# Level products of two chunked recurrences on the 32 columns that a level changes

## The chip, the cores and the metric

The kernel runs on one core of a Trainium2 chip. TensorE (PE) multiplies, VectorE (DVE) and ScalarE (ACT) read PSUM and write SBUF, GpSimd (POOL) works on SBUF alone, SyncE (SP) issues most DMAs. The metric is the time of one launch on the device, in microseconds (us), lower is better. TensorE's clock has two levels here, 2.4 and 1.2 GHz; the profile calls them a granted clock of 1.00 and 0.50.

## The reference, cut to what matters

The whole is a first block (two layers of sparse and latent attention with a feed-forward part) and a second block (two bidirectional recurrences side by side, then a mixture of experts). The change touches only the two recurrences. Both work on chunks of 64 tokens, and each needs for every head and chunk the inverse of a 64x64 triangular matrix with ones on the diagonal. In the gated delta rule that is

```python
lower = jnp.where(strict, jnp.einsum('...id,...jd->...ij', k_beta, k) * decay, 0.0)
a_mat = jnp.eye(CHUNK, dtype=jnp.float32) + lower
sol = lax.linalg.triangular_solve(a_mat, rhs, left_side=True, lower=True, unit_diagonal=True)
```

The other recurrence is written as a scan over tokens, S_t = S_{t-1} (diag(w_t) + a_t b_t^T) + v_t k_t^T, and the kernel brings it into the same chunked form with a triangular system of its own. There are 8 heads of 64 columns in that one (the first recurrence below, `chain_unit`), 4 heads of 128 in the gated delta rule (the second, `inverse` and `recur`), two directions each, and everything is float32.

## The kernel before, in words

A program is written once and run for each engine; `pe_after`, `dve_after`, `act_after` and `pool_after` (L433 and on) emit one step for their engine behind the marks that they are given, and return a mark. `together` steps generators in turn, so the order of the yields is the order of the work in every engine's queue. Each engine takes its own queue in order.

**The inverse by levels.** X is the inverse of the block diagonal so far, Xt its transpose, Mt the transposed system. Level 0 makes pairs of rows right by a mask (`lv0T`). Each of the levels 1 to 5 joins blocks of 2^level rows: the system product M X, a mask (`lv1` to `lv5`, constants of 64 columns for each direction) that keeps what this level needs, giving Y, and the inverse product X Y, the new X; a 32x32-block transpose on DVE then gives the new Xt. The last level makes Xt alone, from Y and Xt.

**First recurrence** (`chain_unit`, L1483). Four steps n = 0 to 3, and in each two chains, one for each direction d. A chain has 8 heads q and 2 chunks c_, a chunk in each half of the partitions. A level product is `in_chunk` (L1509): 16 products of 64x64 by 64x64, each in the partition half of its chunk, the 8 heads beside one another in one PSUM bank (`full[0]`). DVE applies the mask (L1552), ACT copies X out (by `copy_act`, L429), DVE transposes (`turn_blocks`, L431). The value product (L1545) writes the other bank, `full[1]`, and ACT copies it to `av`. Y shares its room with `ak`, the masked key products. Beside the chains run the preparations of the next step (`prep_unit`: L1700 and L1702, the latter with 3 moving columns, L1733, L1756 on PE; L1684 to L1745 on DVE).

**Second recurrence** (`inverse`, L2233). Two pairs of units, n = 0, 1 and then n = 2, 3; a unit has both directions and 4 heads, so again 8 heads q (`in_chunks`, L2157), its mask in L2286. Beside it run the transposes of the keys and values (L2176, L2177), the spreading of the gates (L2199) and `recur` (L2336 to L2400), which moves the state and uses each unit's inverse.

A matmul on float32 leaves two records in the trace, each with its weight load (PEld). So one call of `in_chunk` or `in_chunks` is 32 records.

Of the kernel before, what the change touches and what calls it, by code (L numbers as in the profile page):

```python
# [14 lines left out]
ALU = mybir.AluOpType  # L15
# [5 lines left out]
P = 128  # L21
# [26 lines left out]
RH = 8  # L48
N_EXP = 32
CH = 64  # L50
# [26 lines left out]
def offsets(parts):  # L77
    out, at = {}, 0
    for name, n in parts:
# [12 lines left out]
K2A = offsets([("shift", P), ("shift_n", P), ("shift_p", P), ("eye", CH)]  # L92
              + [(f"{n}{d}", w) for d in range(2) for n, w in (
                  ("cum", P), ("cumx", P), ("col3", 3), ("strictT", CH), ("nstrictT", CH), ("inclT", CH),
                  ("lv0T", CH), ("lv1", CH), ("lv2", CH), ("lv3", CH), ("lv4", CH), ("lv5", CH))])
K2 = offsets([("reset16", T2 * P), ("reset4", T2 * P // 16), ("last0", P), ("last1", P)])


# [9 lines left out]
def constants():  # L108
# [4 lines left out]
    half = ROPE // 2  # L113
# [9 lines left out]
    n = np.abs(rel)  # L123
# [10 lines left out]
    def put_a(name, a):  # L134
        k2a[:, K2A[name]:K2A[name] + a.shape[1]] = a
# [9 lines left out]
    for d in range(2):  # L145
        before = (s < t) if d == 0 else (s > t)
        same = s // CH == t // CH
        ps, pt = s % CH, t % CH
        early = (ps < CH // 2) if d == 0 else (ps >= CH // 2)
        incl = (before | (s == t)) & same  # L150
        put_a(f"cum{d}", 1.0 * incl - 1.0 * (early & same))
        put_a(f"cumx{d}", 1.0 * (before & same) - 1.0 * (early & same))
        c3 = np.zeros((P, 3))
        chunk, first = s[:, 0] // CH, d
        c3[:, 0] = (chunk == first) & early[:, 0]
        c3[:, 1] = ((chunk == first) & ~early[:, 0]) | ((chunk != first) & early[:, 0])
# [12 lines left out]
    put_a("eye", 1.0 * (i == j))  # L169
    k3 = np.zeros((P, K3["all"]), np.float32)  # L170
# [45 lines left out]
def build(nc, stream, experts_in, experts_out, cols, rows, k1, k2, lora, x_in, ctx_in, rel_bias, out):  # L216
    sizes = slab_sizes()
    starts = np.concatenate([[0], np.cumsum(sizes)]).tolist()
    with ExitStack() as ctx:
# [48 lines left out]
        def program(PE=None, DVE=None, ACT=None, POOL=None, SP=None):  # L268
# [264 lines left out]
            def k2a(name, n=P, at=0):  # L533
                return kc2[:, K2A[name] + at:K2A[name] + at + n]
# [940 lines left out]
            half = [slice(0, CH), slice(CH, P)]  # L1475
            QUADS = ((0, 0), (1, 1), (0, 1), (1, 0))
            by8 = lambda a: a.unsqueeze(1).to_broadcast([P, RH, CH])
            eye = k2a("eye", CH)
            exp_scale = math.exp(-0.5)

# [2 lines left out]
            def chain_unit(n, d):  # L1483
# [22 lines left out]
                                      start=True, stop=True)  # L1506
                    return last

                def in_chunk(o, A, B):  # L1509
                    for q in range(RH):  # L1510
                        for c_ in range(2):
                            last = mm(o[half[c_], q, :], A[half[c_], q, :], B[half[c_], q, :], start=True, stop=True)  # L1512
                    return last

                def key_products():
                    last = by_position(0, kT, aT)
# [21 lines left out]
                m_x = dve_after(turned_masks, p)  # L1538
                yield

                def key_values():
# [601 lines left out]
            by_d = kc2[:, K2A["cum0"]:K2A["all"]].rearrange("p (d n) -> p d n", d=2)  # L2143
# [3 lines left out]
            def both_ways(name):  # L2147
                at = K2A[f"{name}0"] - K2A["cum0"]
                return by_d[:, :, at:at + CH].unsqueeze(2).to_broadcast([P, 2, 4, CH])

            def tile_of(n, d):
                return 2 * (n // 2) + (n % 2 if d == 0 else 1 - n % 2)
# [80 lines left out]
            def inverse(n):  # L2233
# [2 lines left out]
                A, B = [bank[2 * (n % 2) + i].rearrange("p (q n) -> p q n", n=CH) for i in range(2)]  # L2236
                X, Mt, Xt, Y, EB, E = [rooms[n][:, i, :, :] for i in range(6)]
                units = units_of(n)

                if not late:  # L2240
                    p = pe_after(lambda: spread_rows(units, (A, gcr), (B, btr)),
# [26 lines left out]
                    lambda: nc.gpsimd.tensor_tensor(eight(EB), eight(EB), eight(Y), ALU.mult), m_beta, g_masks)  # L2268
                yield

                def turned_system():
# [7 lines left out]
                    dve_after(lambda: tt(E, B, E, ALU.mult), p)  # L2279
                yield  # L2280
                a_x = a_xt = m_turned
                for level in range(1, LEVELS):
                    if level > 1:
                        yield
                    p = pe_after(lambda: in_chunks(A, Mt, X), a_x, m_turned)
                    m_y = dve_after(lambda: tt(eight(Y), eight(A), both_ways(f"lv{level}"), ALU.mult), p)  # L2286
                    yield
                    if level < LEVELS - 1:
                        p = pe_after(lambda: in_chunks(A, Xt, Y), m_y, a_xt)
                        a_x = act_after(lambda: copy_act(X, A), p)  # L2290
                        a_xt = dve_after(lambda: turn_blocks(Xt, X), a_x)
                    else:
                        while n + 2 in (2, 3) and n + 2 not in decayed:
                            yield
                        p = pe_after(lambda: in_chunks(B, Y, Xt), m_y, a_xt, *decayed.get(n + 2, ()))

                def scaled():
                    link(tt(Y, B, wide64(beta_of[:, n, :, :]), ALU.mult))
# [862 lines left out]
```

How the kernel before makes its waits and increments, by code:

```python
            def link(ins):  # L274
                if DVE:
                    links["dve"] += 1
                    ins.then_inc(dve_link, 1)
                    DVE.wait_ge(dve_link, links["dve"])
                if ACT:
                    links["act"] += 1
                    ins.then_inc(act_link, 1)
                    ACT.wait_ge(act_link, links["act"])
                if POOL:
                    links["pool"] += 1
                    ins.then_inc(pool_link, 1)
                    POOL.wait_ge(pool_link, links["pool"])
# [1 line left out]
            def settle(eng):  # L289
                for name in ("pe", "dve", "act", "pool"):
                    if c.of(name):
                        eng.wait_ge(done[name], c.of(name))
                if c.sp:
                    eng.wait_ge(loaded, 16 * c.sp)
# [1 line left out]
            def take(b):  # L297
                if PE and bank_free[b]:
                    PE.wait_ge(done[bank_free[b][0]], bank_free[b][1])
                return bank[b]
# [27 lines left out]
            def load_expert(g, mark=None):  # L329
# [4 lines left out]
                full = expert_full[slot_of[g]] if w < N_EXP else extra_full[3 * ((w - N_EXP) // 2) + g % 3]  # L334
                slot = expert_slots[slot_of[g]]
                if w < N_EXP:
                    if SP:
                        if mark:
                            SP.wait_ge(done[mark[0]], mark[1])
                        if g % 3 < 2:
                            e = w + g % 3
# [2464 lines left out]
            def late_weights():  # L2806
                if DVE:
                    DVE.wait_ge(zero_rows, 32)
```

## Time and profile before

| | us |
|---|---|
| three runs | 2027.99, 2029.21, 2038.1 |
| median | 2029.21 |
| the profiled execution, its span | 2038.1 |
| with what lies around its span | 2039.94 |

| in the profiled execution | busy us | share of the span |
|---|---|---|
| PE | 1927.7 | 95% |
| PE, loads of weights | 1187.2 | 58% |
| DVE | 785.0 | 39% |
| ACT | 455.3 | 22% |
| POOL | 125.5 | 6% |

The first recurrence's level products lie between 1143 and 1352 us, the second's between 1495 and 1585 us. Busy shares are means over stages that are bound in different ways, so what the change is worth has to be read from these two stretches.

### The profile page before, as it was taken

How to read it: one execution, taken by the hardware profiler on the slowest of the kernel's cores; microseconds unless marked ns; L12 is line 12 of the kernel's file. 1: busy time of each engine (PE TensorE's matmuls, PEld its weight loads, DVE VectorE, ACT ScalarE, POOL GpSimd, SP SyncE). 2: the span in 40 equal slices, each digit the busy share in tenths (PEclk: the TensorE clock that was granted, in tenths of full speed). 3: DMA queues.
4: the chain of work that ended last, by engine and by line, in shares of the span. 5: the costliest groups of instructions: out<-in, count | busy, mean ns of one | idle time of the engine just before them, and what ended most of it. 6: DMA issues, size and time to landing. Idle time of an engine off the chain costs nothing.

```text
span 2038.1 us, 32081 instructions
## 1 busy us (share of the span) xinstructions
PE 1927.7 (95%) x13774; PEld 1187.2 (58%) x13774; DVE 785.0 (39%) x1678; ACT 455.3 (22%) x981; POOL 125.5 (6%) x127
## 2 busy tenths in 40 slices
PE   7999999999999999999999898889989998799997
PEld 3545578874445648885544678786579743433332
DVE  1474322220266423331123766556366602521113
ACT  2223321110123423320111332212321200111111
POOL 0001000000000100000000011100021100011111
PEclk9999999999999999999999988898979999799999
DMA  8351335543445236434331000111210045479994
GB/s 308 138 237 65 154 131 222 228 150 123 188 173 218 83 124 265 160 153 165 136 124 47 38 3 3 36 32 42 83 43 3 17 169 238 167 315 421 415 411 190
DMA packets 34381, 316.74 MB, mean 155 GB/s; under 512 B 7245, under 2 KB 9813, under 8 KB 13618
## 3 DMA queue, kind: packets, MB, share of 16 engines
q1 hardware_dynamic: 28770, 310.51, 38.7%
q0 software_dynamic: 5472, 4.20, 0.7%
q8 instruction: 110, 1.80, 0.4%
q14 instruction: 29, 0.24, 0.0%
HBM read 332.43 MB, written 14.77 MB: 170 GB/s over the span
## 4 chain that ended last, share of the span: by engine, by line
PE 84%; DVE 8%; DMA 3%; issue 2%; ACT 2%; SPq 0%; ACTq 0%; POOL 0%; DVEq 0%; POOLq 0%
PE pair L1211 14%; PE pair L828 13%; PE pair L1275 7%; PE pair L2867 5%; PE pair L1327 4%; PE pair L1153 3%; PE pair L1189 3%; PE pair L2438 3%; DMA arena<-experts_in 2%; PE pair L2930 2%; PE pair L1916 2%; PE pair L1512 2%; PE pair L2160 2%; PE pair L2874 2%; PE pair L2566 1%
## 5 line engine op out<-in xcount | busy, mean ns | idle before, releaser
L429 ACT ACTIVATE arena<-pair 128x512 f32<-128x512 f32 (+6 forms) x295 | 146.3, 515 | 742.2 <-PE pair L828 195.5
L1211 PE MATMUL pair<-arena,weight_ring 128*128 128x256 f32 (+1 forms) x1536 | 307.4, 362 | 0.0
L1211 PEld LDWEIGHTS pair<-arena,weight_ring 128*128 128x128 f32 x1536 | 271.2, 190 | 36.8 <-issue 4.3
L828 PE MATMUL pair<-weight_ring,arena 128*128 128x512 f32 (+1 forms) x640 | 270.1, 575 | 3.3 <-DMA weight_ring<-stream 3.3
L828 PEld LDWEIGHTS pair<-weight_ring,arena 128*128 128x128 f32 x640 | 119.7, 191 | 133.7 <-issue 127.4
L1275 PE MATMUL pair<-weight_ring,arena 128*128 128x512 f32 x352 | 151.6, 592 | 0.0
L1248 DVE SCALAR_TENSOR_TENSOR arena<-pair,columns,arena 128x255 f32<-128x255 f32 (+1 forms) x176 | 76.7, 477 | 188.1 <-ACT arena L1239 186.6
L1275 PEld LDWEIGHTS pair<-weight_ring,arena 128*128 128x128 f32 x352 | 66.8, 190 | 82.9 <-issue 82.8
L2867 PE MATMUL pair<-arena 128*64 128x512 f32 x276 | 95.4, 618 | 5.2 <-DMA arena<-experts_in 5.2
L2942 DVE TENSOR_TENSOR arena<-pair,arena 128x512 f32<-128x512 f32 x40 | 25.8, 686 | 192.1 <-PE pair L2930 182.9
L1327 PE MATMUL pair<-weight_ring,arena 128*128 128x512 f32 (+2 forms) x224 | 87.3, 548 | 0.9 <-issue 0.9
L2867 PE MATMUL pair<-weight_ring,arena 128*64 128x512 f32 x204 | 80.3, 639 | 6.9 <-ACT arena L2851 3.3
L1512 PE MATMUL pair<-arena 64*64 64x64 f32 x2560 | 82.7, 223 | 3.5 <-DVE arena L1552 3.5
L1512 PEld LDWEIGHTS pair<-arena 64*64 64x64 f32 x2560 | 79.9, 139 | 7.2 <-DVE arena L1552 6.4
L1239 ACT ACTIVATE arena<-pair,columns 128x256 f32<-128x256 f32 x88 | 44.9, 560 | 160.1 <-PE pair L1211 160.1
L1180 DVE TENSOR_TENSOR residual<-residual,pair 128x512 f32<-128x512 f32 x16 | 10.6, 685 | 168.2 <-PE pair L1275 128.7
L1916 PE MATMUL pair<-arena,weight_ring 128*128 128x512 f32 (+1 forms) x192 | 73.1, 538 | 0.0
L1327 PEld LDWEIGHTS pair<-weight_ring,arena 128*128 128x128 f32 x224 | 42.2, 190 | 43.9 <-issue 38.8
L839 POOL TENSOR_TENSOR arena<-arena 128x512 f32<-128x512 f32 (+2 forms) x20 | 21.0, 1051 | 690.0 <-ACT arena L429 690.0
L431 DVE STREAM_TRANSPOSE arena<-arena 128x512 f32<-128x512 f32 x60 | 41.4, 702 | 42.7 <-ACT arena L429 42.3
L1189 PE MATMUL pair<-weight_ring,arena 128*128 128x512 f32 x128 | 56.0, 593 | 0.4 <-issue 0.4
L2160 PE MATMUL pair<-arena 64*64 64x64 f32 x1280 | 47.6, 238 | 9.0 <-DVE arena L431 6.2
(501 smaller groups left out, 2535.7 us busy)
## 6 DMA issues: line engine op xcount, KB each, us to landing
weight_ring<-stream SPq DMA_DIRECT2D x85, 2048.0 KB, 7.3
arena<-experts_in SPq DMA_DIRECT2D x20, 2048.0 KB, 17.9
weight_ring<-experts_in SPq DMA_DIRECT2D x12, 2048.0 KB, 13.4
arena<-experts_out SPq DMA_DIRECT2D x9, 2048.0 KB, 17.7
weight_ring<-experts_out SPq DMA_DIRECT2D x7, 2048.0 KB, 13.3
weight_ring<-stream SPq DMA_DIRECT2D x4, 1024.0 KB, 4.8
arena<-rows_in SPq DMA_DIRECT2D x1, 3264.0 KB, 20.7
weight_ring<-stream SPq DMA_DIRECT2D x2, 1152.0 KB, 5.0
```

The costliest lines, as they stand in the source:

```text
L429: copy_act = lambda dst, src: nc.scalar.activation(dst, src, ACT_F.Copy)
L828: last = mm(bank[b][:, 0:n], hT[:, k, m * P:(m + 1) * P], w[:, k * n:k * n + n], start=(j == 0), stop=(j == KD - 1))
L1153: last = mm(bank[b][:, :], yT[br][:, k, m * P:(m + 1) * P], w[:, k * D + h0:k * D + h0 + 512], start=(k == 0), stop=(k == 3))
L1189: last = mm(bank[b][:, :], hT[:, k, m * P:(m + 1) * P], wo[h][:, 512 * k:512 * k + 512], start=(k == 0), stop=(k == KD - 1))
L1211: last = mm(bank[b][:, j * S + t0:j * S + t1], w[:, at:at + P], hT[:, k, t0:t1], start=(k == 0), stop=(k == KD - 1))
L1248: last = nc.vector.scalar_tensor_tensor(o[:, j, sh:S], bank[b][:, j * S:(j + 1) * S - sh], tap(r, j), o[:, j, sh:S], ALU.mult, ALU.add)
L1275: last = mm(bank[down_bank[2 * m + h]][:, :], hid[:, t, m * P:(m + 1) * P], w[:, (t % 4) * D + h * 512:(t % 4) * D + h * 512 + 512], start ...
L1327: last = mm(bank[b][:, 0:n], left, w[:, k * wide:k * wide + n], start=(k == 0), stop=(k == KD - 1))
L1512: last = mm(o[half[c_], q, :], A[half[c_], q, :], B[half[c_], q, :], start=True, stop=True)
L1916: last = mm(bank[b][:, first_token(i):T2 * P], w[:, at:at + P], uT[:, k, first_token(i):T2 * P], start=(n == 0), stop=(n == KD - 1))
L2160: last = mm(o[half[c_], q, :], A[half[c_], q, :], B[half[c_], q, :], start=True, stop=True)
L2867: mm(gu[CH * j:CH * j + CH, :], xg[i % 2][:, k, j, :], ws[j][:, 512 * k:512 * k + 512], start=(k == 0), stop=False)
```

## The change

Column j of the inverse changes at a level only where bit `level` of j has the value d, which is 32 of the 64 columns. After the change the level products compute these 32 columns alone:

- The constants `lv1` to `lv5` hold the 32 changed columns; a filler (`room`) keeps the size of the constants and of their load.
- `system_products` moves only the changed columns of X, in runs of 2^level elements, through the same 64x64 weights. The mask product works on 32 columns for each head and writes them side by side into one half of Y (`made`). `inverse_products` moves these 32 columns. ACT copies 32 columns for each head back to where they belong in X. The transpose stays whole.
- The last level takes Y whole. Its other half (`kept`), columns of the identity, is written by GpSimd once for each unit: one copy in the first recurrence, behind the value product, and two in the second, behind the turned system. The last product waits for it.
- In the first recurrence the 8 heads spread over both of the chain's banks (`by_head`, window 0), in the order 0, 4, 1, 5, ..., and the value product moves to window 1 of the same banks. The first system product now waits for ACT's copy of the values. Every head stays in the partition half of its chunk (`across` gives the chunk itself).
- In the second recurrence the heads stay in bank A, and ACT's copy becomes two, one for each direction.

```diff
-                  ("lv0T", CH), ("lv1", CH), ("lv2", CH), ("lv3", CH), ("lv4", CH), ("lv5", CH))])
+                  ("lv0T", CH), ("lv1", CH // 2), ("lv2", CH // 2), ("lv3", CH // 2), ("lv4", CH // 2), ("lv5", CH // 2))]
+              + [("room", 5 * CH)])
...
-            put_a(f"lv{level}{d}", 1.0 * (i == j) - 1.0 * (part(2 ** level) & far))
+            changed = np.arange(CH) // 2 ** level % 2 == d
+            put_a(f"lv{level}{d}", (1.0 * (i == j) - 1.0 * (part(2 ** level) & far))[:, changed])
...
+                H2 = CH // 2
+                made, kept = slice(H2 * d, H2 * d + H2), slice(H2 * (1 - d), H2 * (1 - d) + H2)
+                apart = lambda a, level: a.rearrange("p q (n w b) -> p q n w b", w=2, b=2 ** level)[:, :, :, d, :]
+                rows_of = lambda a, level: a.rearrange("p q (n b) -> p q n b", b=2 ** level)
+                across = lambda q, c_: c_
+
+                def system_products(level):
+                    X_ = apart(X, level)
+                    for i in range(4):
+                        for q in (i, 4 + i):
+                            for c_ in range(2):
+                                last = mm(by_head[half[across(q, c_)], q, 0, 0:H2], Mt[half[c_], q, :], X_[half[c_], q, :, :],
+                                          start=True, stop=True)
+                    return last
...
-                            last = mm(full[1][half[c_], h, :], ak[half[c_], q, :], v[half[c_], h, :], start=True, stop=True)
+                            last = mm(by_head[half[c_], h, 1, :], ak[half[c_], q, :], v[half[c_], h, :],
+                                      start=True, stop=True)
...
-                m_av = act_after(lambda: copy_act(av, full[1]), p_av)
-                m_xt = m_av
+                m_av = act_after(lambda: copy_act(av, by_head[:, :, 1, :]), p_av)
+                g_kept = pool_after(lambda: nc.gpsimd.tensor_copy(Y[:, :, kept], by8_half(eye[:, kept])), p_av)
                 for level in range(1, LEVELS):
-                    p = pe_after(lambda: in_chunk(full[0], Mt, X), m_x)
-                    m_y = dve_after(lambda: tt(Y, full[0], by8(k2a(f"lv{level}{d}", CH)), ALU.mult), p)
+                    p = pe_after(lambda: system_products(level), m_x, *([m_av] if level == 1 else []))
+                    m_y = dve_after(lambda: tt(rows_of(Y[:, :, made], level), rows_of(by_head[:, :, 0, 0:H2], level),
+                                               rows_of(by8_half(k2a(f"lv{level}{d}", H2)), level), ALU.mult), p)
                     yield
                     if level < LEVELS - 1:
-                        p = pe_after(lambda: in_chunk(full[0], Xt, Y), m_y, m_xt)
-                        m_x = act_after(lambda: copy_act(X, full[0]), p)
-                        m_xt = dve_after(lambda: turn_blocks(Xt, X), m_x)
+                        p = pe_after(inverse_products, m_y, m_xt)
+                        m_x = act_after(lambda: copy_act(apart(X, level), rows_of(by_head[:, :, 0, 0:H2], level)), p)
+                        m_xt = dve_after(turn_inverse, m_x)
                     else:
-                        p = pe_after(lambda: in_chunk(full[1], Y, Xt), m_y, m_xt)
-                        m_xt = act_after(lambda: copy_act(Xt, full[1]), p)
+                        p = pe_after(turned_inverse, m_y, m_xt, g_kept)
+                        m_xt = act_after(lambda: copy_act(Xt, by_head[:, :, 0, :]), p)
...
+                            x_ = X[half[c_], q, :].rearrange("p (r w b) -> p r w b", w=2, b=b)[:, :, q // 4, :]
+                            last = mm(A[half[c_], q, 0:H2], Mt[half[c_], q, :], x_, start=True, stop=True)
...
+                g_kept = pool_after(kept_columns, m_turned)
...
-                        a_x = act_after(lambda: copy_act(X, A), p)
+                        p = pe_after(inverse_products, m_y, a_xt)
+
+                        def changed_out():
+                            for d in range(2):
+                                b = 2 ** level
+                                x_ = eight(X)[:, d, :, :].rearrange("p h (r w b) -> p h r w b", w=2, b=b)[:, :, :, d, :]
+                                last = copy_act(x_, eight(A)[:, d, :, 0:H2].rearrange("p h (r b) -> p h r b", b=b))
+                            return last
+                        a_x = act_after(changed_out, p)
```

## Rows read from the trace of the kernel before

**Rows 1.** The page: the span, and the granted clock in 40 slices of 51 us

```profile
span 2038.1 us, 32081 instructions
...
PEclk9999999999999999999999988898979999799999
```

**Rows 2.** Windows, L1512 alone, then L2160: us, PE, PEld, PEclk, DMA share, GB/s

```profile
1143.00:1352.00 209.00, 82.71 (x2560) 79.85 (x2560) 0.89 0.05 16
...
1495.00:1585.00 90.00, 47.57 (x1280) 45.22 (x1280) 0.86 0.01 3
```

**Rows 3.** Timeline of one level, step n=3: start us, us, engine, line, operation, tiles, shapes

```profile
1341.49 3.95 PE L1512 MATMUL pair<-arena 64*64 64x64 f32 x128 [0.15 <-DVE arena L1552]
...
1343.62 0.60 ACT L429 ACTIVATE arena<-pair 128x512 f32<-128x512 f32 x1 [0.34 <-PE pair L1512]
1344.24 0.71 DVE L431 STREAM_TRANSPOSE arena<-arena 128x512 f32<-128x512 f32 x1 [0.22 <-ACT arena L429]
1344.88 1.29 DVE L1552 TENSOR_TENSOR arena<-pair,arena 128x512 f32<-128x512 f32 x2
...
1345.59 3.95 PE L1512 MATMUL pair<-arena 64*64 64x64 f32 x128 [0.15 <-DVE arena L1552]
```

**Rows 4.** Timeline: PE groups whose weights and moving operands differ in width

```profile
1153.66 0.95 PE L1702 MATMUL pair<-arena 128*128 128x3 f32 x8
...
1173.17 1.09 PE L1756 MATMUL pair<-constants,arena 128*128 128x128 f32 x8
...
1535.88 3.79 PE L2308 MATMUL pair<-arena 64*128 64x64 f32 x64 [0.59 <-DVE arena L2299]
```

**Rows 5.** Groups by form: count, busy us, mean ns, idle before, releaser

```profile
L1552 DVE TENSOR_TENSOR arena<-pair,arena 128x512 f32<-128x512 f32 x40 | 25.7, 668 | 6.4 <-PE pair L1512 6.4
L1618 DVE TENSOR_TENSOR arena<-pair,arena 128x256 f32<-128x256 f32 x16 | 6.8, 423 | 7.3 <-PE pair L1612 7.0
...
L429 ACT ACTIVATE arena<-pair 128x512 f32<-128x512 f32 x181 | 106.4, 597 | 565.6 <-PE pair L828 188.2 <-PE pair L1545 89.3 <-PE pair L1327 65.3
L429 ACT ACTIVATE arena<-pair 128x256 f32<-128x256 f32 x32 | 12.0, 380 | 28.9 <-PE pair L1087 10.3 <-PE pair L1916 5.8 <-PE pair L1327 5.0
```

**Rows 6.** Timeline: a value product, its copy and the first level's products, step n=0

```profile
1145.51 1.15 PE L1545 MATMUL pair<-arena 64*64 64x64 f32 x32 [0.69 <-DVE arena L431]
...
1146.49 4.91 PE L1512 MATMUL pair<-arena 64*64 64x64 f32 x160
1146.71 0.60 ACT L429 ACTIVATE arena<-pair 128x512 f32<-128x512 f32 x1 [2.18 <-PE pair L1545]
```

**Rows 7.** Timeline: two calls of L2160 at the low clock and at the high

```profile
1505.59 3.68 PE L2160 MATMUL pair<-arena 64*64 64x64 f32 x64
...
1516.03 2.08 PE L2160 MATMUL pair<-arena 64*64 64x64 f32 x64
```

**Rows 8.** Windows, L1996 alone (128x128 weights, 16 moving columns), columns as in rows 2

```profile
1377.69:1384.51 6.82, 4.39 (x41) 4.58 (x41) 1.00 0.00 0
1384.51:1389.60 5.09, 5.09 (x26) 5.09 (x25) 0.50 0.01 3
```

**Rows 9.** Windows: us, PE, PEld, DVE, ACT, POOL busy, PEclk, DMA, GB/s

```profile
1210.43:1213.85 3.42, 3.42 (x64) 3.40 (x64) 0.62 (x1) 0.60 (x1) 0.00 (x0) 0.50 0.00 0
...
1486.91:1510.81 23.90, 18.28 (x272) 17.24 (x272) 13.28 (x20) 4.97 (x7) 9.42 (x8) 0.50 0.11 43
...
1551.77:1558.59 6.82, 6.82 (x84) 6.48 (x84) 3.70 (x7) 1.20 (x2) 2.04 (x2) 0.50 0.01 2
```

**Rows 10.** Windows, L1512 alone (two), then L2160 alone (two), columns as in rows 2

```profile
1156.00:1164.60 8.60, 7.90 (x256) 7.62 (x256) 1.00 0.02 4
1213.85:1221.00 7.15, 6.09 (x200) 5.82 (x198) 1.00 0.02 5
...
1510.81:1535.40 24.59, 17.64 (x512) 16.95 (x512) 0.93 0.01 3
1558.59:1583.40 24.81, 16.32 (x512) 15.61 (x512) 1.00 0.02 4
```

More of the change, by code:

```diff
@@ L1477, in program @@
             by8 = lambda a: a.unsqueeze(1).to_broadcast([P, RH, CH])
+            by8_half = lambda a: a.unsqueeze(1).to_broadcast([P, RH, CH // 2])
             eye = k2a("eye", CH)
@@ L1507, in by_position, with inverse_products, turned_inverse, turn_inverse @@
                     return last
[L1509 to L1512, printed above, removed]
-                    return last
+                H2 = CH // 2
[10 more added lines that the diff above has]
+                                          start=True, stop=True)
+                    return last
+                def inverse_products():
+                    for i in range(4):
+                        for q in (i, 4 + i):
+                            for c_ in range(2):
+                                o = half[across(q, c_)]
+                                last = mm(by_head[o, q, 0, 0:H2], Xt[half[c_], q, :], Y[half[c_], q, made],
+                                          start=True, stop=True)
+                    return last
+                def turned_inverse():
+                    for i in range(4):
+                        for q in (i, 4 + i):
+                            for c_ in range(2):
+                                o = half[across(q, c_)]
+                                last = mm(by_head[o, q, 0, :], Y[half[c_], q, :], Xt[half[c_], q, :], start=True, stop=True)
+                    return last
+                def turn_inverse():
+                    return turn_blocks(Xt, X)
                 def key_products():
@@ L1539, in chain_unit @@
                 yield
+                m_xt = m_x
                 def key_values():
@@ L2141, in program, with both_ways @@
             conv_end = [smoothed[11], *[finished[m] for m in range(TT)]]
-            by_d = kc2[:, K2A["cum0"]:K2A["all"]].rearrange("p (d n) -> p d n", d=2)
+            by_d = kc2[:, K2A["cum0"]:K2A["room"]].rearrange("p (d n) -> p d n", d=2)
             eight = lambda a: a.rearrange("p (d h) n -> p d h n", d=2)
             wide64 = lambda a: a.rearrange("p d h -> p (d h)").unsqueeze(2).to_broadcast([P, RH, CH])
-            def both_ways(name):
+            def both_ways(name, n=CH):
                 at = K2A[f"{name}0"] - K2A["cum0"]
-                return by_d[:, :, at:at + CH].unsqueeze(2).to_broadcast([P, 2, 4, CH])
+                return by_d[:, :, at:at + n].unsqueeze(2).to_broadcast([P, 2, 4, n])
             def tile_of(n, d):
@@ L2238, in inverse, with directions, system_products, inverse_products @@
                 units = units_of(n)
+                H2 = CH // 2
+                flat_room = rooms[n].rearrange("p i q n -> p (i q n)")
+                def directions(i, step):
+                    at = RH * CH * i
+                    return flat_room[:, at:at + 2 * (4 * CH + step)].rearrange("p (d m) -> p d m", d=2)[:, :, 0:4 * CH]
+                made = directions(3, H2).rearrange("p d (h w b) -> p d h w b", w=2, b=H2)[:, :, :, 0, :]
+                def system_products(level):
+                    b = 2 ** level
+                    for q in range(RH):
+                        for c_ in range(2):
+                            x_ = X[half[c_], q, :].rearrange("p (r w b) -> p r w b", w=2, b=b)[:, :, q // 4, :]
+                            last = mm(A[half[c_], q, 0:H2], Mt[half[c_], q, :], x_, start=True, stop=True)
+                    return last
+                def inverse_products():
+                    for q in range(RH):
+                        for c_ in range(2):
+                            at = H2 * (q // 4)
+                            last = mm(A[half[c_], q, 0:H2], Xt[half[c_], q, :], Y[half[c_], q, at:at + H2],
+                                      start=True, stop=True)
+                    return last
                 if not late:
@@ L2269, in inverse, with kept_columns @@
                 yield
+                def kept_columns():
+                    for d in range(2):
+                        at = H2 * (1 - d)
+                        last = nc.gpsimd.tensor_copy(eight(Y)[:, d, :, at:at + H2],
+                                                     eye[:, at:at + H2].unsqueeze(1).to_broadcast([P, 4, H2]))
+                    return last
                 def turned_system():
@@ L2284, in inverse @@
                         yield
-                    p = pe_after(lambda: in_chunks(A, Mt, X), a_x, m_turned)
-                    m_y = dve_after(lambda: tt(eight(Y), eight(A), both_ways(f"lv{level}"), ALU.mult), p)
+                    p = pe_after(lambda: system_products(level), a_x, m_turned)
+                    m_y = dve_after(lambda: tt(made, eight(A)[:, :, :, 0:H2], both_ways(f"lv{level}", H2), ALU.mult), p)
                     yield
                     if level < LEVELS - 1:
-                        p = pe_after(lambda: in_chunks(A, Xt, Y), m_y, a_xt)
-                        a_x = act_after(lambda: copy_act(X, A), p)
+                        p = pe_after(inverse_products, m_y, a_xt)
+                        def changed_out():
+                            for d in range(2):
+                                b = 2 ** level
+                                x_ = eight(X)[:, d, :, :].rearrange("p h (r w b) -> p h r w b", w=2, b=b)[:, :, :, d, :]
+                                last = copy_act(x_, eight(A)[:, d, :, 0:H2].rearrange("p h (r b) -> p h r b", b=b))
+                            return last
+                        a_x = act_after(changed_out, p)
                         a_xt = dve_after(lambda: turn_blocks(Xt, X), a_x)
@@ L2294, in inverse @@
                             yield
-                        p = pe_after(lambda: in_chunks(B, Y, Xt), m_y, a_xt, *decayed.get(n + 2, ()))
+                        p = pe_after(lambda: in_chunks(B, Y, Xt), m_y, a_xt, g_kept, *decayed.get(n + 2, ()))
                 def scaled():
```

1 line of the change is left out of this document (added).

## The prediction

> **What bounds the kernel now.** I read the page's clock line first: TensorE has 2.4 GHz nearly everywhere, and the only long dip lies in the slices of the two recurrences [rows 1]. Then the level products alone. L1512 (first recurrence) and L2160 (second) hold 82.7 and 47.6 us of PE time, and the clock over their stretches is already a mean of 0.89 and 0.86 [rows 2]. 16 small products, both chunks of eight heads, make one call; each product leaves two records, so a call is 32 records. 2560 and 1280 records are 80 and 40 calls, or 1.03 and 1.19 us each.
>
> Then one level in time order, in the last step of the first recurrence, where no preparation runs beside it [rows 3]. The four calls of a level (two chains, a system product and an inverse product each) take 3.95 us of a period of 4.10 (1345.59 less 1341.49). The loop behind the missing 0.15 us goes call, copy (0.60), transpose (0.71), mask product, next call. So PE is the bound, and DVE and ACT fill the rest of the period almost to the end.
>
> **The change, part by part. The moving operand: 64 columns become 32 in 18 of 20 calls of a pair of units** (the last level's second product keeps 64). The question is whether a call gets shorter. Three rows answer it [rows 4]: eight records with 128 weight columns and 3 moving columns take 0.95 us, eight with the same weights and 128 moving columns 1.09 us. Less width saves 0.14 us of the end, not of the pace. The tiles behave alike: 64 records with 128 weight columns and 64 moving columns in 64-row halves take 3.79 us, 59 ns each, where L2160's 64 records with 64 and 64 take 2.08 us, 32 ns each [rows 7]. The wider of weights and moving operand sets the pace, and after the change the 64 weight columns are the wider. I take 0 per call. The other end is a call that halves (0.47 of 0.94 us); it stays as a rival.
>
> **Operands in runs of 2 to 32 columns** have no row for PE. Even at twice the time a column they cost what 64 columns cost, so 0. The changed order of heads and the second bank have no row; I take 0, with a tail of a few ns either way.
>
> **DVE and ACT.** The mask product falls from 668 ns (128x512) to 423 (128x256 out of PSUM), the first recurrence's copy from 597 to 380 [rows 5]: 0.24 x 40 + 0.26 x 20 = 15 us of DVE and 0.22 x 32 = 7 us of ACT. In the second recurrence one copy becomes two of half the width, between 0.38 (they overlap) and 0.76 us; I take no gain. What of it lies on the path: in [rows 3] PE can at most close the 0.15 us and the end of a call, 4.10 to 4 x 0.94 = 3.76 us, 0.34 us a level, in some 8 levels where nothing else runs: 2.7 us. Beside the preparations DVE is late now and then; I give 2 us there. Sum: 5 us less. What is late next is PE itself.
>
> **The new wait.** The value product now shares banks with the level products, so the first system product waits until ACT has copied the values out. Today L1512 starts at 1146.49, right behind the value product, and the copy ends at 1147.31 (1146.71 + 0.60) [rows 6]: 0.82 us in the second chain, part of it covered in the first. Queued behind it on PE are the other chain's calls. About 1 us in each of four steps: 4 us more, between 0 and 7.
>
> **GpSimd's kept halves** (8 copies of 128x256, and 8 of half that size) are wanted four levels later, behind some 12 us of work. If that cover were gone, each would cost one GpSimd operation, which I bound by 0 and 1.0 us. Prepared keys queue on GpSimd in front, not behind. The identity half costs PE nothing. No DMA moves: the constants keep their size.
>
> **The clock.** Here the change costs. L1996 runs 128x128 weights against 16 moving columns without a gap, and within that run the clock goes from 2.4 to 1.2 GHz (1.00, then 0.50) though PE is 100% busy [rows 8]. So a PE that is busy with loading weights does not keep the clock. The Trainium skill, "TensorE: Matmul & The Clock Gate", section "Why this matters for your kernels", sees throughput drop mid-kernel when PE has idle gaps between bursts. By that rule the level loops, which have no such gap, keep 2.4 GHz; L1996 disagrees, and the time by the rule is rival 1.
>
> In the other direction the level products at 64 columns are what brings 2.4 GHz back today [rows 9]: 1210.43 to 1213.85 is almost wholly L1512 at 0.50, and from 1213.85 on the clock is 1.00 [rows 10]; the pattern stands once more, in step n=2. In the second recurrence the low stretches 1486.91 to 1510.81 and 1551.77 to 1558.59 end while L2160 fills a good part of PE. With 32 columns moved in the time of 64 these stretches look half way to L1996. 16 columns lost the clock, 64 bring it back; 32 lies between, and I take it that they don't bring it back, so that the next wide products must.
>
> The price of a call at 1.2 GHz is in [rows 7]: two calls 3.68 us against 2.08, so 0.80 us more each. Where it falls [rows 10]:
> - First recurrence, steps n=1 and n=2: from 1213.85 to 1221.00 there are 200 records, 6 calls, 4.8 us; then four 128x512 products (about 2 us) double, 2.0. Twice 6.8 is 13.6 us.
> - Step n=0: the same 3-column products precede 1156.00 to 1164.60, where the clock holds today; with half the columns in front I count it as lost: 256 records, 8 calls, 6.4, and 2.0 for the wide products: 8.4 us. PE idles about 3 us in these three stretches, which the slower calls fill: minus 3. Sum: 19 us.
> - Second, first pair of units: 1510.81 to 1535.40, 512 records, 16 calls, two of them at the low clock already: 14 x 0.8 = 11.2; other products in between, bounds 2 and 7, taken 4.
> - Second, other pair: 1558.59 to 1583.40, 16 calls, 12.8; PE is 24.8 us busy there without a gap, 16.3 of it L2160, so 8.5 us of others, between nothing and double, taken 4. Sum of both: 32 us.
> - The last step of the first recurrence (20 calls, 16 us) I take as keeping the clock, since its calls follow one another closest.
>
> **Sum:** 19 + 32 + 4 - 5 = 50 us. The profiled execution took 2038.1 us, 9 us over the median of the three runs (2029.21); from the median it gives 2079 us, from the profiled one 2088.
>
> **The rivals.** (1) Paced by weights, but the clock is as before: 32 columns suffice to get 2.4 GHz back. Then -5 and +4 remain: 2028 us. For it: PE stays busy, and 64 columns keep 2.4 GHz even in stretches with gaps. Against it: L1996. It decides at 1213.85, 1510.81 and 1558.59: if the clock is 1.00 behind them, this rival holds.
> (2) Faster: the moving columns set the pace of these diagonal 64x64 tiles and [rows 4] do not carry over. A call takes 0.47 us; the loop is then call, copy, transpose, mask product, call with their waits, 0.47 + 0.2 + 0.43 + 0.64 + 0.49 + 0.47 = 2.7 us instead of 4.1, 1.4 us on some 18 levels less what DVE holds up, 20 us, and 15 us in the second recurrence: 1998 us. For it: half the columns. Against it: the 64x128 tiles of [rows 4].
> (3) The clock is lost in all level loops, the last step's too: 112 calls not yet low x 0.8 = 90, the other products 17 or more, less idle time: about 2130 us. For it: L1996 lost the clock from full speed, not only failed to regain it. Against: wide preparations lie between.
>
> **How the numbers follow.** My forecast (clock not regained) has 0.60, its own range 2045 to 2115 by the bounds above. Rival 1 has 0.19, rival 2 0.14, rival 3 0.07. The predicted time is 2079. The range 2016 to 2118 takes in the forecast and rival 1 and leaves out rival 2 and most of rival 3. A measurement of this kernel tells some 0.5%, 10 us, from no change. Faster: rival 2 and a little of rival 1, 0.16. Same: most of rival 1 and the mild end of the forecast, 0.19. Slower: 0.65.
>
> **What would show it.** A call of 32-column products at 2.4 GHz should still take about 0.94 us (two calls about 2.05); 0.5 us means rival 2. The mask product should show 0.42 us, the copy 0.38. The granted clock should stay 0.50 behind the 3-column products of steps n=1 and n=2 until the 128x512 products, and through most of the second recurrence's levels; 1.00 there means rival 1. A stall of about 0.8 us before the first system product shows the new wait. The prediction is wrong if calls shorten, or if the clock line over both recurrences looks as before.

## The result and the profile after

The changed kernel took 2094.57 us, the median of four runs (2084.38, 2092.23, 2096.91, 2112.2), against 2031.2 for the kernel before: a ratio of 1.0315, 95% interval 1.0251 to 1.0379. That is 63 us slower, where 50 were predicted. The profiled execution has a span of 2095.1 us, 57.0 more than the one of before.

The page of the changed kernel: its span and its granted clock in 40 slices of 52 us.

```profile
span 2095.1 us, 32123 instructions
...
PEclk9999999999999999999999576869966999799999
```

The dip that stood alone in [rows 1] has become a trough of 5 to 8 in the slices of both recurrences, with two slices of 9 between them. Added over the whole execution the clock is at 1.2 GHz for 301 us, before for 152. The three longest stretches, as windows (us, PE, PEld, DVE, ACT, POOL busy, PEclk, DMA share, GB/s):

```profile
1149.13:1190.09 40.96, 40.96 (x570) 36.09 (x567) 18.59 (x33) 11.45 (x23) 0.00 (x0) 0.50 0.01 2
1357.34:1394.89 37.55, 36.65 (x694) 36.52 (x698) 12.24 (x23) 4.52 (x11) 0.40 (x1) 0.50 0.02 8
1538.25:1589.45 51.20, 49.04 (x781) 46.86 (x777) 21.23 (x36) 7.36 (x22) 10.05 (x10) 0.50 0.01 2
```

They lie in step n=0 and in step n=3 of the first recurrence and in the first pair of the second. PE is busy in nearly all of each, and the clock does not come back before the stretch ends.

The groups of the changed lines by form (count, busy us, mean ns, idle before, releaser). L1523 and L1532 are the first recurrence's system and inverse products, L2288 and L2295 the second's, L1541 the last level's product, L1587 the mask, L431 the copy:

```profile
L431 ACT ACTIVATE arena<-pair 128x512 f32<-128x512 f32 x133 | 78.2, 596 | 473.4 <-PE pair L830 188.2 <-PE pair L1579 90.8 <-PE pair L1329 65.3
L1523 PE MATMUL pair<-arena 64*64 64x32 f32 x1280 | 64.2, 270 | 6.3 <-ACT arena L431 6.3
...
L1532 PE MATMUL pair<-arena 64*64 64x32 f32 x1024 | 52.1, 274 | 0.0
...
L2288 PE MATMUL pair<-arena 64*64 64x32 f32 x640 | 32.0, 270 | 7.1 <-DVE arena L433 7.1
...
L2295 PE MATMUL pair<-arena 64*64 64x32 f32 x512 | 25.7, 273 | 0.6 <-DVE arena L2353 0.6
...
L431 ACT ACTIVATE arena<-pair 128x256 f32<-128x256 f32 x64 | 24.4, 384 | 124.6 <-PE pair L1532 95.4 <-PE pair L1089 10.3 <-PE pair L1952 6.0
L1587 DVE TENSOR_TENSOR arena<-pair,arena 128x256 f32<-128x256 f32 x40 | 16.7, 420 | 36.5 <-PE pair L1523 36.4
L431 ACT ACTIVATE arena<-pair 128x128 f32<-128x128 f32 x64 | 14.0, 302 | 172.2 <-PE pair L679 106.3 <-PE pair L2295 65.9
...
L1541 PE MATMUL pair<-arena 64*64 64x64 f32 x256 | 11.5, 265 | 0.0
```

Against [rows 2]: the first recurrence's level products held 82.7 us, now 64.2 + 52.1 + 11.5 = 127.8. The mask takes 420 ns and the copy 384, as [rows 5] let one expect, so DVE and ACT do save their time. New is the idle time ahead of L1523, 6.3 us, all of it for ACT's copy: 0.79 us in each of eight chains. L1541 waits for nothing, so GpSimd's halves are hidden.

Where the time came from, by the starts of groups in the timelines: the first recurrence from the first value product to the values of step n=3 (L1588 before, L1624 after), then up to the second turned-key product of the second recurrence (L2308, L2382). The ends of the two stages, first before, then after:

```profile
1352.98 0.90 PE L1588 MATMUL pair<-arena 64*64 64x64 f32 x24
...
1583.99 1.22 PE L2308 MATMUL pair<-arena 64*128 64x64 f32 x18 [0.59 <-DVE arena L2299]
```

```profile
1395.98 1.08 PE L1624 MATMUL pair<-arena 64*64 64x64 f32 x29
...
1646.02 1.22 PE L2382 MATMUL pair<-arena 64*128 64x64 f32 x18 [0.59 <-DVE arena L2373]
```

43 us are lost by the first mark and 19 more by the second. Behind it the changed kernel is 5 us quicker (449.1 against 454.1 us); the change touches nothing there, and the low clock there adds up to 38 us against 53, so I put this down to the execution, not to the change.

### The profile page after: what moved, and what is told of

Its sections match the earlier page's. It is cut to its first block, busy times and chain, and to the rows that moved or that the text cites. A ratio compares the mean times of both kernels' runs of the same rounds, so it can differ in the third digit from the quotient of the medians.

```text
span 2095.1 us, 32123 instructions
## 1 busy us (share of the span) xinstructions
PE 1992.9 (95%) x13774; PEld 1254.6 (60%) x13774; DVE 772.4 (37%) x1678; ACT 446.7 (21%) x997; POOL 129.9 (6%) x143
## 4 chain that ended last, share of the span: by engine, by line
PE 87%; DVE 6%; DMA 3%; issue 2%; ACT 2%; SPq 0%; ACTq 0%; POOL 0%; DVEq 0%; POOLq 0%
PE pair L1213 14%; PE pair L830 13%; PE pair L1277 7%; PE pair L1329 4%; PE pair L2941 4%; PE pair L1523 3%; PE pair L1155 3%; PE pair L2512 3%; PE pair L1191 3%; DMA arena<-experts_in 2%; PE pair L1532 2%; PE pair L1952 2%; PE pair L3004 2%; PE pair L2948 1%; PE pair L922 1%
## 5 line engine op out<-in xcount | busy, mean ns | idle before, releaser
L431 ACT ACTIVATE arena<-pair 128x512 f32<-128x512 f32 (+6 forms) x311 | 137.7, 466 | 811.3 <-PE pair L830 195.5
L1213 PEld LDWEIGHTS pair<-arena,weight_ring 128*128 128x128 f32 x1536 | 271.2, 190 | 36.8 <-issue 4.3
L2941 PE MATMUL pair<-weight_ring,arena 128*64 128x512 f32 x204 | 74.5, 593 | 6.7 <-ACT arena L2925 3.3
L1523 PE MATMUL pair<-arena 64*64 64x32 f32 x1280 | 64.2, 270 | 6.3 <-ACT arena L431 6.3
L1523 PEld LDWEIGHTS pair<-arena 64*64 64x64 f32 x1280 | 62.4, 197 | 7.2 <-issue 7.2
L1952 PEld LDWEIGHTS pair<-arena,weight_ring 128*128 128x128 f32 x192 | 37.9, 201 | 32.1 <-issue 30.1
L1191 PE MATMUL pair<-weight_ring,arena 128*128 128x512 f32 x128 | 55.9, 592 | 0.0
```

The source lines that it names most:

```text
L431: copy_act = lambda dst, src: nc.scalar.activation(dst, src, ACT_F.Copy)
L1191: last = mm(bank[b][:, :], hT[:, k, m * P:(m + 1) * P], wo[h][:, 512 * k:512 * k + 512], start=(k == 0), stop=(k == KD - 1))
L1213: last = mm(bank[b][:, j * S + t0:j * S + t1], w[:, at:at + P], hT[:, k, t0:t1], start=(k == 0), stop=(k == KD - 1))
L1523: last = mm(by_head[half[across(q, c_)], q, 0, 0:H2], Mt[half[c_], q, :], X_[half[c_], q, :, :], start=True, stop=True)
L1952: last = mm(bank[b][:, first_token(i):T2 * P], w[:, at:at + P], uT[:, k, first_token(i):T2 * P], start=(n == 0), stop=(n == KD - 1))
L2941: mm(gu[CH * j:CH * j + CH, :], xg[i % 2][:, k, j, :], ws[j][:, 512 * k:512 * k + 512], start=(k == 0), stop=False)
```

## The experiments

The theory was the prediction's: 32 columns through 64 weight columns take as long as 64 and do not bring the clock back. The first rival was the layout: columns in runs, two banks, split copies, or the new wait.

**Width alone.** `wide` moves the 32 columns of every level product twice and leaves all else as changed; `wide_first` and `wide_second` do so in one recurrence.

```diff
-  last = mm(by_head[half[across(q, c_)], q, 0, 0:H2], Mt[half[c_], q, :], X_[half[c_], q, :, :],
+  x_ = X_[half[c_], q, :, :].unsqueeze(1).to_broadcast([CH, 2, H2 // 2 ** level, 2 ** level])
+  last = mm(by_head[half[across(q, c_)], q, 0, :], Mt[half[c_], q, :], x_,
             start=True, stop=True)
...
-  last = mm(by_head[o, q, 0, 0:H2], Xt[half[c_], q, :], Y[half[c_], q, made],
-            start=True, stop=True)
+  y_ = Y[half[c_], q, made].unsqueeze(1).to_broadcast([CH, 2, H2])
+  last = mm(by_head[o, q, 0, :], Xt[half[c_], q, :], y_, start=True, stop=True)
```

> The changed kernel, but every level product of both recurrences moves its 32 columns twice, so 64 columns pass through the same weights; masks, copies, banks, waits and GpSimd's halves are those of the change. Theory (the clock): 32 moving columns take as long as 64 but do not keep 2.4 GHz. Then this kernel loses nearly all of the 63 us again: 2030 us (before 2031, less 5 for the masks and copies, plus 4 for the new wait), between 2020 and 2045, the time at the low clock falls from 303 us to about 150, and a call at 2.4 GHz takes 0.94 us in both kernels. Rival (the layout): the columns in runs, the two banks, the split copy or the new wait cost the time: it stays between 2080 and 2110 us.

Measured: 2034.5 us, ratio 0.9983 (0.9963 to 1.0003). The whole loss is gone, with twice the columns moved. The page of `wide`:

```profile
span 2035.9 us, 32123 instructions
...
PEclk9999999999999999999999988888979999799998
```

The trough is gone too (150 us at the low clock). With 64 moving columns the layout, its wait included, costs nothing that shows; what the wait does ahead of narrow products is measured further below.

> The changed kernel, but in the first recurrence alone every level product moves its 32 columns twice. Theory (the clock): the first recurrence ends 43 us later in the changed kernel than before, the second adds 19; the 43 go, 2050 us, between 2040 and 2062. By the shares of the prediction (19 and 32 us) it would be about 2075. Rival (the layout): 2080 to 2110.

Measured: 2055.41 us, ratio 1.0093 (1.0059 to 1.0126).

> The changed kernel, but in the second recurrence alone every level product moves its 32 columns twice. Theory (the clock): the 19 us that the second recurrence adds go, 2075 us, between 2062 and 2085. By the shares of the prediction it would be about 2060. Rival (the layout): 2080 to 2110.

Measured: 2082.92 us, ratio 1.0220 (1.0186 to 1.0254). That lies in the range of the theory and in the rival's, so the comparison with `wide` has to decide. Against `wide`, narrow products in the second recurrence alone cost 0.011 (22 us), in the first alone 0.024 (48 us); together 0.035, and the changed kernel has 0.033. The losses add up, and the first recurrence has the larger share, not the second as predicted.

**Half of the products narrow.** `inverse_wide` moves 32 columns twice in the inverse products alone, the second half of the diff above.

> The changed kernel, but the inverse products of both recurrences move their 32 columns twice; the system products move them once. So half of the level products are narrow. Pace: a call of 32 moving columns and a call of 64 stand side by side here at the same clock; if the 64 weight columns set the pace, both take 0.94 us at 2.4 GHz, if the moving columns do, the narrow one takes about half. Clock: if it goes with how much moves on the mean, the time lies between the two kernels, about 2055 us (2035 to 2075); if any narrow call loses it, it stays at 2085 to 2095; if the wide calls alone are enough to regain it, 2030 to 2037.

Measured: 2047.11 us, ratio 1.0045 (1.0020 to 1.0070), 172 us at the low clock. The pace is seen where both widths follow one another in one chain, at 2.4 GHz, step n=1 (timeline, PE):

```profile
1206.27 1.12 PE L1523 MATMUL pair<-arena 64*64 64x32 f32 x32 [0.79 <-ACT arena L431]
1207.20 2.09 PE L1533 MATMUL pair<-arena 64*64 64x64 f32 x64
1209.09 2.04 PE L1523 MATMUL pair<-arena 64*64 64x32 f32 x64
```

Two calls of 64 columns take 2.09 us, two of 32 columns 2.04. Half the columns save 0.05 us, so the moving columns do not set the pace. That the weights do is carried over from [rows 4] and [rows 7]; no run here changes their width. The time at the low clock lies between that of `wide` (150 us) and that of the changed kernel (301 us): with every second call wide, most of the high clock is kept.

**The new wait.** `own_bank` keeps the narrow products, but puts the heads back into one bank and the values into the other, so that the first system product waits for no copy.

```diff
-  last = mm(by_head[half[across(q, c_)], q, 0, 0:H2], Mt[half[c_], q, :], X_[half[c_], q, :, :],
+  last = mm(full[0][half[across(q, c_)], q, 0:H2], Mt[half[c_], q, :], X_[half[c_], q, :, :],
...
-  last = mm(by_head[half[c_], h, 1, :], ak[half[c_], q, :], v[half[c_], h, :],
+  last = mm(full[1][half[c_], h, :], ak[half[c_], q, :], v[half[c_], h, :],
...
-  p = pe_after(lambda: system_products(level), m_x, *([m_av] if level == 1 else []))
+  p = pe_after(lambda: system_products(level), m_x)
```

> The changed kernel with its narrow products, but in the first recurrence the heads stand in one bank and the values in the other as before the change, so that no system product waits for the copy of the values. Theory (width): the narrow products lose the clock also without the idle time of that wait; only the wait itself goes (it cost 6 us between the two kernels with 64 moving columns): 2088 us, between 2075 and 2096. Rival (idle gap): the 0.79 us of idle TensorE ahead of each chain's first system product is what makes the clock fall right behind it, at 1149 and 1357 us; without the wait the clock of the first recurrence is as before, which gives back most of its 43 us: 2050 us or less.

Measured: 2076.48 us, ratio 1.0195 (1.0149 to 1.0241). The interval lies under that of the changed kernel. The time is at the lower edge of the theory's range, but more than the wait's 6 us went, and less than the rival wanted: neither was right as it stood. So the wait was put back by itself (`own_bank_wait`, the last line of the diff undone), beside two kernels run before:

> The changed kernel once more, unaltered, on the chip of the three runs beside it: its ratio to the kernel before should be 1.03 again (1.025 to 1.038). Its trace is to show whether the places where the clock falls in the first recurrence (1149 us for 41, 1282 for 31, 1357 for 38) repeat in another execution. If they do, they belong to the kernel; if they stand elsewhere, only their sum does.

> The kernel with narrow products and the heads in one bank, without the wait for the values, once more, beside the changed kernel and the one with that wait put back. Expected: a ratio of 1.02 (1.015 to 1.025) as before, 15 to 25 us under the changed kernel.

> As the kernel with narrow products and the heads in one bank, but the first system product of the first recurrence waits for the copy of the values again. Banks and the order of the values are those of before the change, only the wait is the changed kernel's. Theory (the idle time ahead of narrow products helps to lose the clock): as slow as the changed kernel, a ratio of 1.03, some 18 us or more over the kernel without the wait. Rival (the two banks cost the time, not the wait): as fast as the kernel without the wait, a ratio of 1.02, or 6 us over it, the wait itself.

Measured, on one chip: the changed kernel again 2104.32 us, ratio 1.0330 (1.0284 to 1.0377); without the wait 2066.40, ratio 1.0151 (1.0106 to 1.0195); with the wait put back 2101.32, ratio 1.0315 (1.0268 to 1.0363). The banks cost nothing that shows. **The wait costs 35 us here when the products behind it are narrow**; against the first run of `own_bank` (2076.48 us) it would be 25. The time at the low clock goes with it: 251 us without it, 333 with it. Step n=3 shows where. PE's timeline in the changed kernel (start, us, line, records, in brackets the idle time before):

```profile
1355.53 1.15 PE L1579 MATMUL pair<-arena 64*64 64x64 f32 x32 [1.86 <-DVE arena L1568]
1357.46 1.92 PE L1523 MATMUL pair<-arena 64*64 64x32 f32 x32 [0.79 <-ACT arena L431]
1359.16 1.98 PE L1579 MATMUL pair<-arena 64*64 64x64 f32 x32
1361.92 1.92 PE L1523 MATMUL pair<-arena 64*64 64x32 f32 x32 [0.78 <-ACT arena L431]
1363.62 3.64 PE L1532 MATMUL pair<-arena 64*64 64x32 f32 x64
```

and without the wait (`own_bank_again`):

```profile
1343.82 1.97 PE L1579 MATMUL pair<-arena 64*64 64x64 f32 x32 [1.93 <-DVE arena L1568]
1345.58 1.86 PE L1523 MATMUL pair<-arena 64*64 64x32 f32 x32
1347.26 1.95 PE L1579 MATMUL pair<-arena 64*64 64x64 f32 x32
1349.00 1.75 PE L1523 MATMUL pair<-arena 64*64 64x32 f32 x32
1350.58 2.03 PE L1532 MATMUL pair<-arena 64*64 64x32 f32 x64
```

In the first there are two pauses of 0.79 us between values and system products, and from 1357 us on two calls take 3.64 us. In the second PE starts at the low clock and has no such pause, and from 1350.46 us on two calls take 2.03. Its windows around that point:

```profile
1340.22:1350.46 10.24, 8.31 (x188) 8.12 (x180) 7.06 (x11) 1.19 (x2) 0.80 (x2) 0.50 0.28 94
1350.46:1369.00 18.54, 18.31 (x655) 18.17 (x655) 9.90 (x19) 4.80 (x11) 0.00 (x0) 1.00 0.02 4
```

In this execution of the changed kernel the clock falls just in the first pause. That is not what the wait does in general: in `after_again` and `own_bank_wait` it has fallen earlier, at 1353.75 and 1355.85 us, ahead of the values, as it has in both executions without the wait. What the wait decides in this step is whether the clock comes back. The low stretch of `own_bank_wait`, with the pauses of 0.79 us in it, lasts four times as long as the one above:

```profile
1355.85:1400.23 44.38, 40.62 (x797) 40.09 (x793) 17.09 (x30) 5.84 (x13) 0.80 (x2) 0.50 0.07 24
```

The edit adds the wait alone, so its price is shown. Why a pause this short keeps the clock low ahead of narrow products, and not ahead of wide ones, no run here tells.

**One step alone.** `wide_last_step` moves the columns twice in step n=3 of the first recurrence and nowhere else.

> The changed kernel, but the level products of the last step (n=3) of the first recurrence, and no others, move their 32 columns twice. The prediction took this step as keeping its clock also with narrow products; the trace of the changed kernel has it low for 37.55 us, and the delay of the step's end against before grows there from 28.3 to 43.0 us. Theory: those 14.7 us are the narrow products of this step, so they go: 2080 us, between 2070 and 2086. Rival: the step inherits a low clock from the steps before, and its own width does not matter: 2088 to 2100, no change against the changed kernel.

Measured: 2090.69 us, ratio 1.0246 (1.0200 to 1.0293). By microseconds it is the rival's figure. But the changed kernel itself was 2104.32 when it ran again, and the two intervals overlap, so the time decides nothing. The step's own length does, measured from the values of one step to the values of the next (for n=0 from the first value product), with the two stages beside it:

| us | n=0 | n=1 | n=2 | n=3 | first, sum | second |
|---|---|---|---|---|---|---|
| before | 34.5 | 57.8 | 61.4 | 56.7 | 210.2 | 231.0 |
| changed | 51.3 | 61.7 | 69.6 | 71.4 | 254.0 | 250.0 |
| changed, again | 45.2 | 61.6 | 75.6 | 72.1 | 254.4 | 250.1 |
| `own_bank_wait` | 45.1 | 64.9 | 75.5 | 71.4 | 256.9 | 250.8 |
| `own_bank` | 40.5 | 63.3 | 61.1 | 55.9 | 220.7 | 249.8 |
| `own_bank_again` | 43.8 | 62.3 | 65.2 | 54.9 | 226.2 | 250.0 |
| `wide_last_step` | 45.1 | 64.9 | 75.6 | 57.3 | 242.9 | 254.8 |
| `wide_second` | 53.9 | 61.7 | 74.0 | 71.4 | 261.0 | 224.0 |
| `wide` | 34.4 | 55.7 | 58.4 | 56.8 | 205.4 | 230.3 |
| `own_bank_wide_again` | 33.4 | 53.9 | 56.8 | 54.6 | 198.7 | 230.1 |

Each entry is the distance between two starts of groups in the timeline, each row from one execution. In the last column executions of one kernel can differ by 5 us (`own_bank_wide` has 224.8, its repetition 230.1). Step n=3 is 57.3 us with wide products, 71.4 to 72.1 with narrow ones behind the wait. So the 14.7 us that it lost are its own and not inherited. The step falls to 54.9 and 55.9 as well when only the wait goes: there either remedy is enough. In n=1 the wait changes little, and in the second recurrence, which has no such wait, only the width counts.

**What is worth keeping.** `own_bank_wide` has 64 moving columns, the banks of before and no wait; masks and copies have half the width.

```diff
-  last = mm(full[0][half[across(q, c_)], q, 0:H2], Mt[half[c_], q, :], X_[half[c_], q, :, :],
+  x_ = X_[half[c_], q, :, :].unsqueeze(1).to_broadcast([CH, 2, H2 // 2 ** level, 2 ** level])
+  last = mm(full[0][half[across(q, c_)], q, :], Mt[half[c_], q, :], x_,
...
   m_y = dve_after(lambda: tt(rows_of(Y[:, :, made], level), rows_of(full[0][:, :, 0:H2], level),
                              rows_of(by8_half(k2a(f"lv{level}{d}", H2)), level), ALU.mult), p)
```

> As the kernel in which all level products move their 32 columns twice, and in the first recurrence the heads stand in one bank and the values in the other as before the change, so that no system product waits for the copy of the values. What is left of the change are the masks and copies of half the width, the columns in runs and GpSimd's halves. Theory: the new wait costs 4 us (0 to 7), so this kernel takes 2026 us, 5 us under the kernel before, between 2018 and 2032. Rival: the wait is covered by the other chain's products and masks and copies are off the path: 2030 us, no change against the kernel before.

Measured: 2028.29 us, ratio 0.9961 (0.9941 to 0.9981). That is in the theory's range, and the interval leaves out the rival's 1.000, though by microseconds the two lay only 4 us apart.

> The kernel with 64 moving columns, half-width masks and copies and no new wait, once more, to narrow its interval: expected 0.996 of the kernel before, 8 us less, between 0.993 and 0.999. If it was a matter of the executions that fell together: 1.000.

Measured on another chip: 2026.36 us, ratio 0.9957 (0.9938 to 0.9975), by the ratio 9 us under the kernel before. It is the fastest of all kernels here. The level in step n=3 (timeline, PE):

```profile
1331.37 2.03 PE L1534 MATMUL pair<-arena 64*64 64x64 f32 x64
...
1335.10 2.03 PE L1534 MATMUL pair<-arena 64*64 64x64 f32 x64
```

A period of 3.73 us for four calls, without a pause of PE, against 4.10 in [rows 3].

## Why the prediction was right, and where it was not

**Right: a narrower moving operand shortens no call.** What [rows 4] show, the 64x128 tiles among them, carried over to the 64x64 tiles: 2.04 us for two calls at 2.4 GHz, 2.05 predicted. With that rival 2 (1998 us) is out.

**Right in the main: narrow products do not bring the clock back, and wide ones do.** The prediction placed 32 columns between the 16 of L1996 [rows 8] and the 64 of [rows 9] and chose the side of L1996. `wide` shows it: the same kernel with 64 columns is back at 0.9983. The sign that it named holds as well. In step n=1 the clock falls behind the 3-column products, stays at 0.50 with PE busy all the time, and returns about 1 us behind the four 128x512 products (L1769), 17 us later (windows, then timeline):

```profile
1227.63:1244.69 17.06, 17.06 (x260) 14.46 (x258) 10.53 (x16) 4.05 (x9) 5.74 (x4) 0.50 0.01 2
```

```profile
1239.95 3.78 PE L1769 MATMUL pair<-arena 128*128 128x512 f32 x4
1243.66 2.51 PE L1532 MATMUL pair<-arena 64*64 64x32 f32 x64
```

Step n=3 without the wait is the exception: there the clock comes back among narrow calls, with two value products of 64 columns between them. Rival 1 (2028 us) is out.

**Right: DVE, ACT and GpSimd.** Mask 420 ns and copy 384 (423 and 380 predicted). The two copies of the second recurrence are 128x128, a quarter and not half of the old one, 302 ns each on the group's mean, which holds copies of another line too. The two overlap, and a pair of them takes 0.46 us in the changed kernel's timeline, against 0.60 us for one copy before:

```profile
1580.40 0.46 ACT L431 ACTIVATE arena<-pair 128x128 f32<-128x128 f32 x2 [4.65 <-PE pair L2295]
```

So the zero was a little too careful. GpSimd's copies are hidden. The gain was put at 5 us and is 9 in `own_bank_wide`; the level period was put at 3.76 us and is 3.73. Where the other 4 us come from was not taken apart.

**Wrong: the new wait was priced by its length alone.** "4 us more, between 0 and 7" is right for wide products: 2034.5 us in `wide` against 2028.29 without the wait on the same chip, 6 us (in the table 205.4 against 198.7). Ahead of narrow ones it costs 25 to 35, most of it as time at the low clock. The prediction put the wait and the clock into separate terms; they belong together.

**Wrong with it: the last step "taken as keeping the clock, since its calls follow one another closest".** They would have: without the wait n=3 is as short as before (55 to 56 us against 56.7). The wait broke their sequence just there, and the clock that had fallen ahead of them, or fell in the pause, did not return. This term was 0 and measured 14.7 us. Step n=0 was put at 8.4 and took 17 in one execution and 11 in the next, n=1 at 6.8 and took 4, n=2 at 6.8 and took 8 and 14. The first recurrence thus lost 44 us instead of 18 (19 and 4 less 5). With the wait gone the other two terms fit: 19 less 5 is 14 us, and by the table `own_bank` lost 10.5 and `own_bank_again` 16.0. Rival 3 had n=3 lost as well, but nothing coming back in between, and its 2130 us were not reached.

**Too large: the second recurrence**, 32 us predicted, 19 measured. For the second pair all 16 calls were counted as low. The windows of L2288 alone, the system products (us, PE, PEld, PEclk, DMA, GB/s), show it otherwise:

```profile
1538.25:1589.45 51.20, 16.62 (x295) 15.98 (x291) 0.50 0.01 2
...
1603.10:1630.41 27.31, 9.17 (x160) 8.79 (x160) 0.50 0.01 2
1630.41:1646.00 15.59, 4.11 (x128) 3.89 (x128) 1.00 0.01 4
```

Of the second pair's system products, 32 records run at 2.4 GHz ahead of 1603.10 us, 160 at the low clock, and behind 1630.41 us, where the clock is back, 128 at 2.4 GHz again. That pair lost 9 us, not 16.8. The first pair lost 10, not 15.2, though its calls were low as counted. Part of their length went into time in which PE had stood idle, as the windows of all engines over that pair show, first before, then after:

```profile
1480.00:1540.00 60.00, 50.80 (x1071) 46.66 (x1071) 36.16 (x54) 14.01 (x23) 14.88 (x12) 0.77 0.10 37
```

```profile
1530.00:1592.00 62.00, 56.20 (x916) 53.87 (x916) 29.28 (x47) 10.39 (x27) 15.71 (x16) 0.55 0.02 8
```

PE is idle for 9.2 us of the one and 5.8 of the other, which accounts for 3.4 of the 5 us. The prediction took such idle time off in the first recurrence and forgot it here.

**The rule that was set aside.** The Trainium skill, "TensorE: Matmul & The Clock Gate", section "Why this matters for your kernels", ties lost throughput to idle gaps between bursts. The traces do not bear that out as it stands: PE is busy for 40.96 of 40.96 us in the first of the long stretches and the clock stays at 1.2 GHz, and the second recurrence is slower by 19 us without a new gap (PE's idle time ahead of its level products is 7.7 us, before 9.0). Idle time matters all the same, since two pauses of 0.79 us decide over n=3; the gaps that the section speaks of are longer than these, so it would not have priced them. The prediction set idle gaps aside because of L1996, and then did not ask what the one pause that the change itself adds would do to the clock.

**In sum**, the errors partly cancel: the first recurrence lost 44 us instead of 18, the second 19 instead of 32. The total was 13 us short of 63; in proportion it is nearer than either part, and that is in part luck.

Open stays how far the second recurrence's loss would shrink if its remaining pauses were gone; this was not tried.

## What to carry to other kernels

Leaving out columns of the moving operand saved nothing here with weights of 64 columns, 2.04 us against 2.09 for two calls; check a pair of rows with equal weights and different widths first, and look whether those products are what brings the clock back. Half-width masks and copies can be had without narrow products: move what fills the width, read only what is needed. And an added wait on PE has to be priced together with what runs behind it: the same pauses of 0.79 us cost 6 us in all ahead of wide products and 25 to 35 ahead of narrow ones.

## What the runs showed of the hardware that was not expected

The same narrow products run at either clock: 18.31 of 18.54 us busy at 2.4 GHz in `own_bank_again`, 40.96 of 40.96 busy at 1.2 GHz in the changed kernel. It looks as if they hold the level that they find, which is a guess and not shown: what lifts it at 1350.46 us, where the value products of 64 columns stand among narrow calls, was not taken apart, and where it falls among narrow calls in the first recurrence, 3-column products (n=1, 1227.63 us) or the pauses (n=0, 1149.13 us) stand just ahead.

The place where the clock is lost belongs to the program more than to the execution: in n=3 the low stretch is 37.6 us long in the changed kernel and 44.4 in `after_again`, `own_bank_wait` and `wide_second`, all with narrow products behind the wait, and 10.2 in both without it. Its length varies elsewhere: in two executions of the changed kernel 41.0 and 27.3 us in n=0, 30.7 and 44.4 in n=2.
